# One 512-column pass for the values of all heads, and gates and branches moved between the keys of attention B

**Profiler page.** One profiled execution on the slowest core, in us unless ns is written; L12 is line 12 of the kernel. 1 busy time (PEld: TensorE's weight loads), 2 busy tenths in 40 slices (PEclk: granted clock), 3 DMA queues, 4 the chain that ended last, 5 costly groups with the idle time before them and its releaser, 6 DMA issues.

```text
span 334.8 us, 4698 instructions; the slowest of 8 cores (333.4 to 335.4 us)
## 1 busy us (share of the span) xinstructions
PE 323.7 (97%) x1850; PEld 278.9 (83%) x1850; DVE 234.8 (70%) x321; ACT 206.5 (62%) x301; POOL 3.1 (1%) x14
## 2 busy tenths in 40 slices
PE   8889999999999999999999999999999999999992
PEld 3789999887988888888899998887887888888882
DVE  1025659779865237768872845898899998888784
ACT  2003659776668126586674768958699777776530
POOL 3000000000000000000000000000000000000000
PEclk9999999999999999999999999999999999999999
DMA  6999998999960020332655999999999999999401
GB/s 179 294 331 354 277 327 268 303 295 344 340 213 0 2 85 40 127 125 93 208 204 187 260 320 322 316 333 331 344 338 330 350 326 341 337 333 307 140 0 63
DMA packets 12431, 81.07 MB, mean 242 GB/s; under 512 B 1517, under 2 KB 1518, under 8 KB 3322
## 3 DMA queue, kind: packets, MB, share of 16 engines
q1 hardware_dynamic: 12410, 80.79, 74.1%
HBM read 80.26 MB, written 0.52 MB: 241 GB/s over the span
## 4 chain that ended last, share of the span: by engine, by line
PE 84%; DMA 8%; ACT 3%; DVE 3%; issue 1%; SPq 0%; ACTq 0%; DVEq 0%
PE pair L1404 24%; PE pair L1406 24%; PE pair L1405 24%; DMA raw<-weights 8%; PE pair L1444 4%; ACT w_hi L912 2%; PE pair L1630 2%; PE pair L1605 1%; PE pair L1608 1%; PE pair L1567 1%; DVE w_lo L1161 1%; PE pair L1471 1%; PE pair L1418 1%; PE pair L1419 1%; PE pair L1423 1%
## 5 line engine op out<-in xcount | busy, mean ns | idle before, releaser
L1161 DVE TENSOR_TENSOR w_lo<-raw,w_hi 128x1024 fp32r<-128x1024 f32 (+1 forms) x116 | 133.1, 1200 | 28.4 <-ACT w_hi L912 28.2
L912 ACT ACTIVATE w_hi<-raw 128x1024 fp32r<-128x1024 f32 (+1 forms) x116 | 114.0, 1038 | 16.9 <-DMA raw<-weights 10.3
L1405 PE MATMUL pair<-w_lo,x_hi 128*128 128x512 f32 (+1 forms) x272 | 92.3, 339 | 0.0
L1404 PE MATMUL pair<-w_hi,x_hi 128*128 128x256 f32 (+1 forms) x252 | 85.3, 338 | 0.2 <-DVE x_lo L1167 0.2
L1406 PE MATMUL pair<-w_hi,x_lo 128*128 128x256 f32 (+1 forms) x252 | 84.6, 336 | 0.0
L1405 PEld LDWEIGHTS pair<-w_lo,x_hi 128*128 128x128 f32 x272 | 51.6, 190 | 5.6
L1404 PEld LDWEIGHTS pair<-w_hi,x_hi 128*128 128x128 f32 x252 | 47.8, 190 | 5.0 <-issue 0.4
L1406 PEld LDWEIGHTS pair<-w_hi,x_lo 128*128 128x128 f32 x252 | 47.8, 190 | 5.0
L1404 PE MATMUL pair<-x_hi,w_hi 128*128 128x512 f32 (+1 forms) x80 | 29.9, 374 | 0.0
L1406 PE MATMUL pair<-x_hi,w_lo 128*128 128x512 f32 (+1 forms) x80 | 29.5, 369 | 0.0
L1405 PE MATMUL pair<-x_lo,w_hi 128*128 128x512 f32 (+1 forms) x80 | 29.4, 368 | 0.0
(11 more groups left out here) (207 smaller groups left out, 418.6 us busy)
## 6 DMA issues: line engine op xcount, KB each, us to landing
raw<-weights SPq DMA_DIRECT2D x68, 1024.0 KB, 12.8
x_raw<-x_all SPq DMA_DIRECT2D x3, 1024.0 KB, 25.8
norm_in<-norms SPq DMA_DIRECT2D x4, 512.0 KB, 15.5
raw<-weights SPq DMA_DIRECT2D x3, 512.0 KB, 9.6
xc<-x_conv SPq DMA_DIRECT2D x1, 520.0 KB, 4.7
raw<-weights SPq DMA_DIRECT2D x2, 256.0 KB, 6.5
x_raw<-x_all SPq DMA_DIRECT2D x1, 512.0 KB, 19.4
x_res<-x_own SPq DMA_DIRECT2D x1, 512.0 KB, 8.7
```

What stands on the lines that cost most here:

```text
L912: act.activation(hi[:, cols], raw[slot(b)][:, cols], ACT.Copy).then_inc(split_hi, 1)
L1161: dve.tensor_tensor(w_lo[slot(b)][:, cols], raw[slot(b)][:, cols], f32(hi[:, cols]), ALU.subtract)\
L1404: pe.matmul(sums, stat_hi, mov_hi, start=first, stop=False)
L1405: pe.matmul(sums, stat_hi, mov_lo, start=False, stop=False)
```

**Starting point.**

| what | before |
|---|---|
| time, median of 2 runs | 337.9 us (337.57 to 338.23) |
| profiled execution: time, span of its slowest core | 337.68 us, 335.4 us |
| TensorE (PE) busy, matmuls | 323.7 us (97%), 1850 |
| VectorE (DVE) busy | 234.8 us (70%) |
| ScalarE (ACT) busy | 206.5 us (62%) |
| DVE subtraction of half a block (w_lo), mean | 1.200 us |
| ACT rounding of half a block (w_hi), mean | 1.038 us |
| mean granted TensorE clock, median of each die | 0.996 and 0.995 |
| DMA | 81.07 MB, mean 242 GB/s |

**Computes.**

```
proj = x @ w_in            # x is 1024 x 1024, float32
qa, ka, va, qb, kb, vb, cb, cc, cu = split(proj)
y_a = window_sink_attention(qa, ka, va, sink)
y_b = differential_attention(qb, kb, vb, lam, subln_g, lambda_init)   # 4 heads, vb is 1024 x 512
y_c = short_gated_conv(cb, cc, cu, conv_w)
gates = sigmoid(x @ w_gate + b_gate)          # 3 x 1024 columns
merged = gates[0] * (y_a @ w_branch[0]) + gates[1] * (y_b @ w_branch[1]) + gates[2] * (y_c @ w_branch[2])
x = layer_norm(ALPHA * x + merged @ w_out)
gate, up = split(x @ w_ffn_in)
x = layer_norm(ALPHA * x + (silu(gate) * up) @ w_ffn_down)
```

**Patch.** The weights of V come as two blocks of 512 rows and all 512 columns, where they were two blocks of all rows and 256 columns. Both are taken at the first `v` step; for each token tile all 8 row tiles are summed into one 512-column bank, tiles 0 and 1 first with block 0 and then with block 1. V of all heads is done before the first gate. In attention B the steps of the late V are gone; gates 2 to 5 and branches 2, 3 and the halves of branch 5 stand at new places between keys, scores and values, and splits of blocks into high and low are placed one by one, the low part also in halves. Units 3 and 4 (a gate with its branch) have changed places, and ring buffers that overlay other tiles are taken up at other points.

```diff
-UNITS = [(2, 0), (2, 1), (0, 0), (1, 0), (0, 1), (1, 1)]
+UNITS = [(2, 0), (2, 1), (0, 0), (0, 1), (1, 0), (1, 1)]
...
         take(("v", 0))
-        values(0, 0, 1)
-        do(("x", 1))
-        values(0, 1, 2)
-        do(("x", 2))
-        values(0, 2, 4)
-        do(("x", 3), ("picks",))
+        take(("v", 1))
+        do(("v", 0, 0), ("x", 1), ("v", 1, 0), ("v", 0, 1), ("x", 2), ("v", 1, 1), ("v", 2), ("v", 3), ("x", 3), ("picks",))
         for j in range(4, KT):
-            values(0, j, j + 1)
+            do(("v", j))
             splits(1)
         leave(("v", 0))
+        leave(("v", 1))
...
-        keys(3, 1)
-        do(("bturn", 1), ("weights", 1))
-        his(1)
-        gate(3, 0)
+        do(("bturn", 1), ("weights", 1))
+        los(1)
+        self.queue.append((SPLIT_BUFFERS + MORE, "tile"))
+        keys(3, 1)
         his(1)
-        gate(3, 1)
-
+        gate(3, 1)
+        do(("bvalue", 1), ("bmix", 2))
+        his(1)
+        do(("bscores", 3))
+        los(1)
         self.away = False
...
-        take(("v", 1))
-        values(1, 0, 1)
-        do(("bturn", 2), ("weights", 2), ("bmix", 3))
-        his(1)
-        values(1, 1, 2)
...
+        gate(4, 0)
+        do(("bturn", 2), ("weights", 2))
-        his(1)
-
-        do(("bvalue", 2), ("weights", 3), ("sqrt",))
-        los()
+        his(1)
+        do(("bmix", 3))
+        los(2)
         gate(4, 1)
-        do(("bvalue", 3), ("rms",))
+        do(("bvalue", 2), ("bturn", 3), ("weights", 3))
...
+        take(("branch", 3))
+        do(("branch", 3, 0))
+        his(1)
+        los(1)
+        do(("sqrt",), ("bvalue", 3), ("rms",))
         gate(5, 0)
+        do(("branch", 3, 1))
+        leave(("branch", 3))
         do(("ybturn",))
...
-RING_GROWS = {AT["branch", 4]: range(RING, RING + EARLY),
-              AT["out", 0, 0]: range(RING + EARLY + MORE, RING + EARLY + MORE + LATE),
-              AT["gate", 5, 0] + RING + EARLY + LATE: range(RING + EARLY, RING + EARLY + MORE)}
+RING_GROWS = {AT["branch", 4]: range(RING + EARLY + MORE, RING + EARLY + MORE + LATE),
+              AT["out", 0, 1]: range(RING, RING + EARLY),
+              AT["ffn", 0, 0] + 2: range(RING + EARLY, RING + EARLY + MORE)}
...
                 elif b == AT["v", 0]:
                     load_x(0)
+                elif b == AT["v", 1]:
                     load_x(1)
+                elif b == AT["v", 1] + 1:
                     load_x(2)
-                elif b == AT["v", 0] + 1:
+                elif b == AT["v", 1] + 2:
                     load_x(3)
...
-                    for kt in range(KT):
-                        if j == 0 and part == 0 and kt % 2 == 0:
-                            pe.wait_ge(split_lo, parts_split(0, kt // 2))
...
-                        cols = slice(2 * PART * kt, 2 * PART * kt + 2 * PART)
-                        ins = three(sums, x_hi[:, j, kt, :], x_lo[:, j, kt, :], w_high[:, cols],
-                                    w_low[:, cols], kt == 0, kt == KT - 1)
+                    for part in a[1:] or range(2):
+                        w_high, w_low = hi_lo(("v", part))
+                        for kt in range(4):
...
+                            cols = slice(HALF * kt, HALF * kt + HALF)
+                            ins = three(value_sums(j), x_hi[:, j, 4 * part + kt, :], x_lo[:, j, 4 * part + kt, :],
+                                        w_high[:, cols], w_low[:, cols], part == kt == 0, part == 1 and kt == 3)
```

More of the change, by code:

```diff
@@ L103, in __init__ @@
         self.steps = []
-        self.hi_steps, self.lo_steps = 0, 0
+        self.hi_steps, self.lo_steps, self.lo_half = 0, 0, 0
         self.hi_buffer, self.hi_before = {}, {}
@@ L121, in his, with low @@
             self.hi_steps += 1
+    def low(self, halves):
+        for _ in range(min(halves, 2 * (self.hi_steps - self.lo_steps) - self.lo_half)):
+            self.steps.append(("lo", self.lo_steps, self.lo_half))
+            self.lo_steps += self.lo_half
+            self.lo_half = 1 - self.lo_half
     def los(self, most=RING):
-        for _ in range(min(most, self.hi_steps - self.lo_steps)):
-            self.steps.append(("lo", self.lo_steps))
-            self.lo_steps += 1
+        self.low(2 * most - self.lo_half)
     def splits(self, most=RING):
@@ L151, in write @@
         do, take, leave = self.do, self.take, self.leave
-        his, los, splits = self.his, self.los, self.splits
+        his, los, low, splits = self.his, self.los, self.low, self.splits
         def gate(u, part):
@@ L172, in keys @@
                 leave(("k", h // 2))
-        def values(part, first, last):
-            for j in range(first, last):
-                do(("v", part, j))
         do(("own",))
@@ L186, in write @@
                     do(("x", 0))
+                    splits(1)
                 do(("conv", w, part))
@@ L240, in write @@
         do(("aturn",))
[L241 to L248, removed]
         gate(2, 0)
-        splits()
-        keys(2, 1)
-        do(("bturn", 0), ("weights", 0))
+        his(1)
         gate(2, 1)
         do(("sigmoid", 2))
-        splits()
+        los(1)
+        his(1)
+        do(("avalue",), ("bscores", 0))
+        los(1)
+        keys(1, 0)
@@ L256, in write @@
+        do(("yaturn",))
+        keys(1, 1)
+        his(1)
+        branch(2)
+        do(("bmix", 0), ("bscores", 1))
+        los(1)
+        do(("merge", 2))
+        keys(2, 0)
+        do(("bturn", 0), ("weights", 0))
+        his(1)
+        keys(2, 1)
+        los(1)
+        gate(3, 0)
+        do(("bvalue", 0), ("bmix", 1), ("bscores", 2))
+        his(1)
         keys(3, 0)
-        do(("bmix", 1), ("bvalue", 0), ("bscores", 2))
-        branch(2)
+        do(("bturn", 1), ("weights", 1))
@@ L259, in write @@
+        los(1)
+        self.queue.append((SPLIT_BUFFERS + MORE, "tile"))
+        keys(3, 1)
         his(1)
-        do(("merge", 2))
-        los()
-        keys(3, 1)
-        do(("bturn", 1), ("weights", 1))
-        his(1)
-        gate(3, 0)
+        gate(3, 1)
         do(("bvalue", 1), ("bmix", 2))
-        los()
         his(1)
         do(("bscores", 3))
-        gate(3, 1)
+        los(1)
         self.away = False
         self.queue += [(SPLIT_BUFFERS + n, None) for n in range(MORE)]
-        los()
@@ L276, in write @@
-        take(("v", 1))
-        values(1, 0, 1)
-        do(("bturn", 2), ("weights", 2), ("bmix", 3))
         his(1)
-        values(1, 1, 2)
[L281 to L287, removed]
-        gate(4, 0)
[L289 to L293, removed]
+        gate(4, 0)
+        do(("bturn", 2), ("weights", 2))
@@ L303, in write @@
         do(("ybturn",))
+        los(1)
         his(1)
-        do(("sigmoid", 4))
         gate(5, 1)
-        los()
+        do(("sigmoid", 3), ("sigmoid", 4), ("sigmoid", 5))
         his(1)
[L309 to L312, removed]
-        his(1)
-        branch(4)
-        do(("mturn", 0), ("merge", 4))
-        his(1)
-        branch(5)
+        los(1)
+        branch(4)
+        do(("merge", 4), ("merge", 3))
+        take(("branch", 5))
+        do(("branch", 5, 0), ("mturn", 0), ("branch", 5, 1))
@@ L318, in write @@
+        leave(("branch", 5))
+        his(2)
+        los(1)
         do(("merge", 5))
@@ L326, in write @@
                 if kh == half == 0:
[L327 to L331, removed]
-                else:
-                    los()
-                his(1)
+                    do(("mturn", 1), ("seed",))
+                    his(1)
+                    do(("sqrt",))
+                if kh == 0:
+                    los(1)
+                    his(1)
+                elif half == 0:
+                    low(1)
+                    do(("resid", 0))
+                    his(1)
+                else:
+                    do(("resid", 1), ("resid", 2))
         do(("busy",), ("norm1",), ("x1turn", 0), ("x1turn", 1))
@@ L734, in gate_sums @@
         def gate_sums(u):
-            return pair[3 if u in (1, 5) else 1][:, halves(0)]
+            n, half = ((1, 0), (3, 0), (1, 0), (1, 0), (0, 1), (3, 0))[u]
+            return pair[n][:, halves(half)]
         small_sums = pair[3][:, HALF:WIDTH]
@@ L775, in x1_sums, with value_sums @@
             return pair[2][:, HALF * (q % 2):HALF * (q % 2) + QUARTER]
-        def value_sums(part, j):
-            return pair[(3, 0)[part]][:, HALF * (j % 2):HALF * (j % 2) + 2 * PART]
+        def value_sums(j):
+            return pair[3][:, halves(j % 2)]
         def f32(ap):
@@ L811, in load_block @@
                 elif slot(b) >= RING + EARLY + MORE:
-                    sp.wait_ge(v_summed, KT - 1 + 4 + 2 * (slot(b) - RING - EARLY - MORE))
+                    if slot(b) == RING + EARLY + MORE:
+                        sp.wait_ge(k_summed, 6)
+                    else:
+                        sp.wait_ge(block_used, used(("k", 1)))
                 sp.dma_start(raw[slot(b)][:, :], weights[b]).then_inc(raw_landed[slot(b)], 16)
@@ L850, in _ @@
                     load_x(0)
```

(90 more changed lines are left out.)

**Predicted.** The prediction took TensorE to bound the kernel nearly everywhere and summed 337.9 - 1.9 (cheaper V) + 0.3 (start of V) + 0.3 (attention B) = 336.6 us, with a range from 335.2 to 340.5 us.

**Effect.** Slower: a run takes 2.5% more time than it did.

The changed kernel takes 346.57 us (median of 11 runs, 344.43 at the lowest) against 337.86 us of the kernel before: ratio 1.0248, 95% interval 1.0221 to 1.0276. It is slower by 2.5%. The ratio is that of the mean times without the two slow runs of the changed kernel (349.60 and 370.83 us). The profiled execution took 345.48 us, with a span of 343.7 us on the slowest core, core 6.

A forecast was written before the change was run, and what follows sets the result against it.

The forecast's parts named there:

- V gets 1.9 us cheaper: In V, 384 matmuls of 256 columns (46.1 us) become 192 of 512 (44.2 us): 1.9 us off the path.
- 0.3 us of waits at the start of V: At the start of V, the second weight block now precedes the second piece of x; 0.3 us allowed for waits.
- The DMA moves the same bytes: Over the whole kernel, the DMA's bytes stay the same; no time was put against it.
- TensorE waits for nobody, so the change is worth what it takes from TensorE's own stream: TensorE bounds nearly everywhere, busy 323.7 of 335.4 us, never stopping through attention B; gain is its saved work less any bubble.
- VectorE at 88% costs 0.3 us: In attention B without late V, VectorE's share rises from 70% to 88%; a delayed split or softmax costs 0.3 us.
- Strongest way to the other side: VectorE falls behind in attention B, 344 us: In attention B, four heads each leave TensorE waiting 2 us for weights: 8 us more, 344 us; slower by over 2%, 0.08.

**Why the prediction was wrong.**

The main cause: the late half of V was 23.0 us of matmuls that needed one block of weights, and they stood just before the part of the kernel that needs a block every 2.8 us or so (12 matmuls of 0.23 us). While TensorE worked on them, the DMA filled the ring, and ScalarE and VectorE split blocks and made the softmax ahead. The change moved that work to the front, where the ring was full already and nothing could be gained from the time. With the whole change 4.6 us were lost up to the layer norm and 5.1 us in the FFN, against 2.4 us won in V.

Two runs show it. With V early and the order of attention B as it was, the kernel was as slow (ratio 1.0263) as with the whole change (1.0248). With 192 matmuls that do nothing put into that kernel in the places of the late V, their 23.0 us cost only 12.4 us, and the stretches behind V came out as in the kernel before to 0.1 us (medians of the cores). What the late V had covered depends on the order. In the old order without it, TensorE waited 2.8 us for a softmax and then ran for some microseconds at the lower clock (0.57 of the full clock was granted over 8 us), so that part of the 10.6 us that came back is clock and not waits. In the new order it waited for splits, sums and the layer norm, with the clock at 1.00.

Point by point:

- *V gets 1.9 us cheaper.* Right. Matmuls of 512 columns came every 0.230 us, and V took 44.3 us where it took 23.7 plus 23.0: 2.4 us less. The mechanism, one matmul of 0.230 us for two of 0.120 us, was right.
- *0.3 us of waits at the start of V.* Right in the median: 44.3 us is 0.1 us above 192 x 0.230. The slowest core took 45.7 us.
- *The DMA moves the same bytes*, put at no cost at all. This is the first of two terms that failed. The bytes are the same, but the time in which they can move is not. In this kernel a block can be fetched only when a place in the ring is free. In the early V the DMA moved 167 GB/s over 46.0 us: V used two blocks in all, and the queue of weights stood 42.9 us in one wait for TensorE. In the K part from 138 to 196 us it moved 103 GB/s. From 196.0 us on it ran at 332 to 333 GB/s to its last block, 42.2 MB. The kernel before began the same 42 MB at 183.5 us. Its last block landed at 312.9 us, that of the changed kernel at 321.1 us (medians of the cores). An estimate from these rows shows why the head start counts: at 332 GB/s a block of 1.05 MB takes 3.2 us, and TensorE uses it in 2.8 us, so that the FFN eats up some 0.4 us of it per block.
- *TensorE waits for nobody, so the change is worth what it takes from TensorE's own stream.* That held for the kernel before: with half the FFN's bytes and half the splits of 13 blocks taken away it gained nothing (ratio 0.9985). But it said nothing of how near the next limits were. The trace of the kernel before has a sign of it: on seven of its eight cores the last matmul of the FFN starts 14.9 to 15.4 us after the last block of weights has landed. With V early and the old order that distance is 14.9 to 15.0 us on all eight, which reads as the least that the end of the FFN needs behind its last block. So on these cores the stream had some half a microsecond or less to spare. 23 us less of TensorE ahead of the FFN brought up two limits at once. One is the stream, which restarts 12.5 us later; the other shows in the busy time of VectorE from that restart to the layer norm, 74% before and 92% after.
- *VectorE at 88% costs 0.3 us.* This is the second term that failed, by its size: 4.6 us were lost up to the layer norm. The average over some 77 us hid that the load is not even (VectorE was busy 65% of the time from 138 to 196 us, and 92% from there to the layer norm), and in an order fixed by the program a split that stands ahead of the last head's output delays it: ScalarE worked 5.2 us on two blocks and a table before it came to the output of the last head, and TensorE stood for VectorE's scaling of it.
- *Strongest way to the other side: VectorE falls behind in attention B, 344 us.* The direction was right and its chance, 0.08, too low, but the place was not: among the heads, from 138 to 196 us, TensorE was busy 57.98 of 58.00 us, and it waited only from the last head's output on. That the forecast of this case, 344 us, lies near the 346.57 us measured is in part luck. VectorE and ScalarE were one of two causes. With half the splits taken away from branch 3 to the second FFN step, the time did not fall (ratio 1.0304): what was won before the FFN was lost in it, waiting for blocks. With half the FFN's bytes alone it fell by about 1.5 us, to 344.9 us, and some 4 of the 5.1 us lost in the FFN stayed. With both it fell to 338.14 us (ratio 1.0016).

The Trainium skill, "Perfetto Trace Analysis", section "Optimization Strategy", says that a kernel can have several regimes with a different most-contended engine in each, and that interleaving them may help. The traces here agree from the other side: the change took a dense stretch away from ahead of one that lives on the DMA and the splits, and matmuls put back there got 10.6 of their 23.0 us for nothing. The same page, section "Engine Utilization", gives 358 GB/s as the HBM peak of a core; the late stream ran at 332 to 333 GB/s, which is 93% of that.

What stays open: with both reliefs the changed kernel is still at a ratio of 1.0016 where the kernel before, relieved in nearly the same way (13 blocks for 15), is at 0.9985, although its V is shorter. The medians of the stretches put 1.2 us of this before the layer norm and 2.5 us in the FFN; its trace shows 0.9 us of wait for a split of hidden rows and 0.4 us for a split of weights there, and the rest was not taken apart. Which splits would have to move to win back the part that the splits cause was not tried. The matmuls that do nothing were tried in the old order of attention B only. The change also takes up the ring's extra buffers at other points, which was not tried by itself; the kernel with these matmuls has the new points too, and its stretches were those of the kernel before.

**What to carry to other kernels.**

Ask of a piece of work not only what it costs, but how much of the other engines' work and of the weight stream goes on under it: a dense stretch that needs few bytes is worth most just ahead of the stretch that needs many. Before moving it, compare in the rows by stretch the DMA share and the busiest helper engine in what is left behind: here, where the DMA was at 1.00 almost up to its last block and VectorE went from 74% to 92%, the saving on TensorE did not arrive. And relieve two suspects both alone and together: here two limits of nearly equal length each hid the gain of removing the other (344.9 and 348.3 us alone, 338.1 us together).

**What the runs showed of the hardware that was not expected.**

Nothing new of the hardware itself. One surprise is how exact the cover was: 192 matmuls without any use, 23.0 us long, made all stretches after the early V equal to those of the kernel before within 0.1 us in the medians of the cores. It was only just enough: the last block of weights landed at 331.4 us, and on four of the eight cores the last matmul of the FFN started 14.9 to 15.0 us behind it, as on every core of the same kernel without these matmuls, where the stream reads as what set the end.

The other is what one wait brought with it. In the kernel with V early and the old order, TensorE stood 2.8 us for a softmax in an otherwise dense stretch (55.19 us busy of the 58 us from 138 to 196 us on core 3), and was then granted 0.57 of its clock over 8 us; matmuls of 512 columns started 0.427 us apart there and 0.230 us apart at the full clock.
